# A's third and fourth tiles on normalised h, and another choice of units in fp16 parts

**Profile.** One profiled execution on the slowest core, in us unless ns is written; L12 is line 12 of the kernel. 1 busy time (PEld: TensorE's weight loads), 2 busy tenths in 40 slices (PEclk: granted clock), 3 DMA queues, 4 the chain that ended last, 5 costly groups with the idle time before them and its releaser, 6 DMA issues.

```text
span 217.8 us, 7497 instructions; the slowest of 8 cores (215.6 to 217.8 us)
## 1 busy us (share of the span) xinstructions
PE 205.0 (94%) x2542; PEld 201.8 (93%) x2542; DVE 173.3 (80%) x392; ACT 144.5 (66%) x308; POOL 59.4 (27%) x109
## 2 busy tenths in 40 slices
PE   7999999999999899989979999999999999989960
PEld 7989999999999899979979998999999999989960
DVE  1456689799985894998379999999999997899504
ACT  4204768899556566566708697898988996997330
POOL 3012335999710500000020022322123232023300
PEclk9999999999999999999999999999999999999998
DMA  5999999999999999999999999999999999980002
GB/s 117 276 315 337 340 322 342 348 340 340 343 336 336 337 310 309 339 337 336 340 348 321 336 312 301 310 339 322 343 334 342 339 334 349 337 299 7 3 0 102
DMA packets 10261, 64.10 MB, mean 294 GB/s; under 512 B 1264, under 2 KB 1776, under 8 KB 2928
## 3 DMA queue, kind: packets, MB, share of 16 engines
q1 hardware_dynamic: 10080, 63.42, 87.6%
q10 hardware_dynamic: 144, 0.21, 0.3%
HBM read 62.89 MB, written 0.73 MB: 292 GB/s over the span
## 4 chain that ended last, share of the span: by engine, by line
PE 81%; DVE 6%; issue 5%; ACT 3%; POOL 2%; DVEq 1%; ACTq 0%; POOLq 0%
PE banks L563 34%; PE banks L587 14%; PE banks L582 14%; PE banks L583 14%; PE sums L623 3%; POOL root_col L497 2%; ACT w_hi L736 2%; ACT sums L882 1%; PE sums L606 1%; DVE merged L1120 1%; DVE w_lo L959 1%; DVE f_conv L1253 1%; DVE picked L928 0%; DVE sums L1248 0%; DVE merged L1281 0%
## 5 line engine op out<-in xcount | busy, mean ns | idle before, releaser
L959 DVE SCALAR_TENSOR_TENSOR w_lo<-w_ring,w_hi 128x1024 f16<-128x1024 f32 x75 | 90.9, 1231 | 6.0 <-ACT w_hi L736 6.0
L736 ACT ACTIVATE w_hi<-w_ring 128x1024 f16<-128x1024 f32 x75 | 77.0, 1044 | 5.8 <-DMA w_ring<-weights 5.8
L582 PE MATMUL banks<-h_hi,w_hi 128*128 128x138 f16 (+2 forms) x424 | 57.0, 223 | 1.0 <-DVE h_lo L1149 0.8
L583 PE MATMUL banks<-h_lo,w_hi 128*128 128x138 f16 (+2 forms) x424 | 57.0, 222 | 0.0
L582 PEld LDWEIGHTS banks<-h_hi,w_hi 128*128 128x128 f16 x424 | 40.9, 97 | 2.2 <-issue 1.9
L583 PEld LDWEIGHTS banks<-h_lo,w_hi 128*128 128x128 f16 x424 | 41.1, 97 | 0.2
L587 PE MATMUL banks<-h_hi,w_lo 128*128 128x138 f16 (+2 forms) x424 | 35.1, 223 | 0.4 <-issue 0.2
L513 POOL TENSOR_TENSOR conv_a<-conv_a,tap_product 128x148 f32<-128x148 f32 x55 | 28.8, 545 | 12.3 <-ACT tap_product L768 8.8
L528 POOL TENSOR_TENSOR act_lo<-f_act,act_hi 128x136 f16<-128x136 f32 x21 | 16.4, 782 | 53.7 <-ACT act_hi L889 53.7
L563 PE MATMUL banks<-h_norm,w_ring 128*128 128x138 f32 (+1 forms) x240 | 28.7, 282 | 0.0
L587 PEld LDWEIGHTS banks<-h_hi,w_lo 128*128 128x128 f16 x424 | 27.5, 97 | 1.0 <-issue 0.9
(11 more groups left out here) (119 smaller groups left out, 270.6 us busy)
## 6 DMA issues: line engine op xcount, KB each, us to landing
w_ring<-weights SPq DMA_DIRECT2D x57, 1024.0 KB, 14.4
w_ring<-w_quarters SPq DMA_DIRECT2D x4, 256.0 KB, 6.5
w_ring<-w_halves SPq DMA_DIRECT2D x2, 512.0 KB, 8.8
g_and_x<-x_first SPq DMA_DIRECT2D x1, 340.0 KB, 3.3
g_and_x<-x_second SPq DMA_DIRECT2D x1, 336.0 KB, 4.8
par<-params SPq DMA_DIRECT2D x1, 295.0 KB, 10.3
y_t<-merged SPq DMA_DIRECT2D x1, 204.0 KB, 2.0
y_t<-merged ACTq DMA_DIRECT2D x1, 204.0 KB, 2.2
```

Of the source, the lines that this page charges most:

```text
L582: pe.matmul(bank(n, width), rounded, hi(k), start=k == 0, stop=False)
L583: pe.matmul(bank(n, width), rounded, lo(k), start=False, stop=False)
L736: act.activation(w_hi[:, q % PIECE_RING, :], raw_piece(q), ACT.Copy, scale=W_SCALE).then_inc(w_hi_done, 1)
L959: dve.scalar_tensor_tensor(w_lo[:, q % PIECE_RING, :], raw_piece(q), W_SCALE, w_hi[:, q % PIECE_RING, :], ALU.mult, ALU.subtract).then_inc ...
```

**Timings so far.**

| | before |
|---|---|
| median of 3 runs | 220.08 us (219.71 to 220.20) |
| profiled execution, its own time | 219.3 us |
| its span on the slowest core | 217.8 us (cores 215.6 to 217.8) |
| TensorE busy | 205.0 us (94%) |
| VectorE busy | 173.3 us (80%) |
| ScalarE busy | 144.5 us (66%) |
| GpSimd busy | 59.4 us (27%) |
| weights from HBM | 63.4 MB, at about 335 GB/s until 192 us |

**Computes.**

```python
h = rms_norm(x, norm1_g)
z = h @ w_in
a_val, a_gate, b_g, c_g, b_val, gates = split(z)     # 512 | 512 | 512 | 512 | 512 | 2 x 1024
u = a_val * sigmoid(a_gate)
u = causal_dwconv(u, st_a, dw_a)                     # 31 taps
u = silu(layer_norm(u + b_dw_a, ln_a_g, ln_a_b))     # over the 512 channels
y_a = u @ w_a_out
v = causal_dwconv(c_g * b_val, st_b, dw_b)           # 3 taps
y_b = (b_g * v) @ w_b_out
g_a, g_b = split(sigmoid(gates + b_gate))
x = x + (g_a * y_a + g_b * y_b) @ w_o
h = rms_norm(x, norm2_g)
f_gate, f_val = split(h @ w_up)
x = x + (silu(causal_dwconv(f_gate, st_f, dw_f)) * f_val) @ w_down
y = rms_norm(x, final_g)
```

**Change tried.** A's tiles 2 and 3 are computed on normalised h, kept now in all 168 columns; their gate goes from PSUM through one sigmoid on ScalarE. Tile 3 of A is computed in fp16 parts. Of B only tile 1 is (before: tiles 0 and 1), of the merge gates GB the last three are (before: none). The pieces in fp16 parts ahead of GA are eight instead of six. GpSimd keeps all 31 taps of conv tile 2; VectorE had the last five. The placing of taps, products and pieces changes with it.

```diff
-SPLIT_B = 2
-SPLIT_GB = 0
+NORMED_A, SPLIT_A = (2, 3), (3,)
+SPLIT_B = (1,)
+SPLIT_GB = 3
 SPLIT_MERGE = 7
...
-A_UNITS = []
-B_UNITS = [unit(j) for j in range(SPLIT_B) for unit in (BC, BV, BG)]
+A_UNITS = [unit(j) for j in SPLIT_A for unit in (AG, AV)]
+B_UNITS = [unit(j) for j in SPLIT_B for unit in (BC, BV, BG)]
 GB_UNITS = [GB(m) for m in range(KD - SPLIT_GB, KD)]
...
-LOWERED_BEFORE_GATE = [[], [], [], [0, 1]]
-LOWERED_BEFORE_U = [[], [], [], [2, 3]]
-B_AFTER_GATES = B_FIRST + min(6, len(B_UNITS))
-B_BESIDE = [[q for q in range(B_AFTER_GATES + 3 * j, B_AFTER_GATES + 3 * j + 3) if q < GB_FIRST] for j in range(KB)]
+ROUNDED_BESIDE_B = [[(2, 3), (0, 4)], [], [], []]
+LOWERED_BEFORE_CV, LOWERED_BEFORE_Q = [[2], [], [], []], [[3, 4], [], [], []]
 WO_ROUNDED_BESIDE_YA = [[], [4], [], [5], [], [], [], []]
...
-POOL_AHEAD, DVE_AHEAD = 14, 8
-TAPS_BEFORE_GATE, TAPS_BEFORE_U, TAPS_BEFORE_CV = [0, 0, 0, 3], [0, 0, 3, 0], [0, 0, 4, 8]
+POOL_AHEAD, DVE_AHEAD = 14, 12
+TAPS_BEFORE_U = [0, 0, 3, 3]
+TAPS_BEFORE_CV = [2, 4, 4, 6]
 TAPS_BETWEEN_B = 2
...
 CONV_POOL, CONV_DVE = (0, 2), (1, 3)
-HANDED_AT = 26
+HANDED_AT = 31
...
 PRODUCTS = 6
+PRODUCTS_AMONG_A = [4,0,6,4]
 PRODUCTS_BESIDE_B, PRODUCTS_BESIDE_GB = 9, 3
...
-        h_hi = sbuf("h_hi", [P, KD, W_CV], F16)
-        h_lo = sbuf("h_lo", [P, KD, W_CV], F16)
+        h_hi = sbuf("h_hi", [P, KD, W_ALL], F16)
+        h_lo = sbuf("h_lo", [P, KD, W_ALL], F16)
         kept = sbuf("kept", [P, N_STATES])
...
             h_raw = mixer_sbuf("h_raw", [P, KD, W_ALL])
-            h_norm = mixer_sbuf("h_norm", [P, KD, W_CV])
+            h_norm = mixer_sbuf("h_norm", [P, KD, W_ALL])
             conv_a = mixer_sbuf("conv_a", [P, KA, 2 * CONV_SEG])
...
                     if n in SPLIT_UNITS:
-                        split_unit(n, width, lambda k: h_hi[:, k, c0 - C_CV:], lambda k: h_lo[:, k, c0 - C_CV:])
+                        split_unit(n, width, lambda k: h_hi[:, k, c0:], lambda k: h_lo[:, k, c0:])
                     else:
-                        unit(n, lambda k: h_norm[:, k, c0 - C_CV:], width)
+                        unit(n, lambda k: h_norm[:, k, c0:], width)
...
                 unit(AV(1), raw, W_ALL)
-                for j in range(2, KA):
-                    unit(AG(j), raw, W_ALL)
-                    unit(AV(j), raw, W_ALL)
-                pe.wait_ge(h_norm_done, 2)
-                pe.wait_ge(h_hi_done, 2)
-                pe.wait_ge(h_lo_done, 2)
+                for j in NORMED_A:
+                    if j == NORMED_A[0]:
+                        pe.wait_ge(h_norm_done, 2)
+                    if j == SPLIT_A[0]:
+                        pe.wait_ge(h_hi_done, 2)
+                        pe.wait_ge(h_lo_done, 2)
+                    normed_unit(AG(j), 0, W_ALL)
+                    normed_unit(AV(j), 0, W_ALL)
                 for j in range(KB):
...
                     act.wait_ge(*evacuated(AG(j)))
-                    if j >= 2:
-                        act.wait_ge(gate_rs_done, j - 1)
                     act.activation(gate_sig[:, j % 2, :], gate_in[:, j % 2, :], ACT.Sigmoid).then_inc(gate_done, 1)
+                def sigmoid_normed(j):
+                    act.wait_ge(unit_done, AG(j) + 1)
+                    act.wait_ge(gate_rs_done, j - 1)
+                    act.activation(gate_sig[:, j % 2, :], bank(AG(j), W_ALL), ACT.Sigmoid,
+                                   scale=unscale(AG(j))).then_inc(evacuated(AG(j))[0], 1)
...
                 sigmoid_gate(1)
-                conv_a_products(3)
-                sigmoid_gate(2)
-                conv_a_products(4)
+                conv_a_products(PRODUCTS_AMONG_A[0])
+                sigmoid_normed(2)
+                conv_a_products(PRODUCTS_AMONG_A[1])
                 round_weights(0)
                 round_weights(1)
-                conv_a_products(2)
+                conv_a_products(PRODUCTS_AMONG_A[2])
+                sigmoid_normed(3)
+                conv_a_products(PRODUCTS_AMONG_A[3])
                 round_weights(2)
-                sigmoid_gate(3)
-                for q in range(3, B_AFTER_GATES):
-                    round_weights(q)
-                    if q > 4:
-                        conv_a_products(1)
                 for j in range(KB):
...
                                    scale=unscale(BC(j))).then_inc(evacuated(BC(j))[0], 1)
-                    for q in B_BESIDE[j]:
+                    for ahead, q in ROUNDED_BESIDE_B[j]:
+                        conv_a_products(ahead)
                         round_weights(q)
-                    conv_a_products(PRODUCTS_BESIDE_B)
+                    conv_a_products(PRODUCTS_BESIDE_B - sum(ahead for ahead, _ in ROUNDED_BESIDE_B[j]))
...
                     a, b = H_HALVES[half]
-                    dve.tensor_tensor(h_norm[:, a:b, :], h_raw[:, a:b, C_CV:], rows(rs1[:, C_CV:], b - a),
+                    dve.tensor_tensor(h_norm[:, a:b, :], h_raw[:, a:b, :], rows(rs1[:, :], b - a),
                                       ALU.mult).then_inc(h_norm_done, 1)
...
                     dve.wait_ge(unit_done, AG(j) + 1)
-                    if j >= 2:
-                        dve.wait_ge(gate_done, j - 1)
                     dve.tensor_tensor(gate_in[:, j % 2, :], bank(AG(j), W_ALL), rs1[:, :],
...
                         normalise_h(1)
-                    elif j < 3:
-                        lower_h(j - 1)
+                    else:
+                        lower_h(0)
                     dve.wait_ge(gate_done, j + 1)
...
                                       ALU.mult).then_inc(gate_rs_done, 1)
-                    for q in LOWERED_BEFORE_U[j]:
-                        lower_weights(q)
-                    conv_a_taps(TAPS_BEFORE_U[j])
                     if j == 0:
...
+                def normed_u(j):
+                    dve.wait_ge(*evacuated(AG(j)))
+                    gated_u(j, gate_sig[:, j % 2, :], unscale(AV(j)))
...
                 raw_gate_u(0)
-                for j in range(1, KA):
-                    for q in LOWERED_BEFORE_GATE[j]:
+                raw_gate_u(1)
+                lower_h(1)
+                conv_a_taps(TAPS_BEFORE_U[2])
+                lower_weights(0)
+                normed_u(2)
+                lower_weights(1)
+                conv_a_taps(TAPS_BEFORE_U[3])
+                normed_u(3)
+                for j in range(KB):
+                    for q in LOWERED_BEFORE_CV[j]:
                         lower_weights(q)
-                    conv_a_taps(TAPS_BEFORE_GATE[j])
-                    raw_gate_u(j)
-                for q in range(4, B_AFTER_GATES):
-                    lower_weights(q)
-                for j in range(KB):
                     conv_a_taps(TAPS_BEFORE_CV[j])
...
                             conv_a_taps(1)
+                    for q in LOWERED_BEFORE_Q[j]:
+                        lower_weights(q)
                     dve.wait_ge(unit_done, BG(j) + 1)
...
                                              ALU.mult, ALU.mult).then_inc(evacuated(BG(j))[0], 1)
-                    for q in B_BESIDE[j]:
-                        lower_weights(q)
```

**Outcome.** Run time went up by 0.86%.

| | before | after |
|---|---|---|
| median, 8 runs each | 220.14 us | 222.18 us |
| ratio after / before | | 1.0086 (95% interval 1.0048 to 1.0123) |
| profiled span, slowest core | 217.8 us | 219.8 us |
| TensorE / VectorE busy | 205.0 / 173.3 us | 204.0 / 176.0 us |
| ScalarE / GpSimd busy | 144.5 / 59.4 us | 146.9 / 66.4 us |

A forecast was written before the change was run, and what follows sets the result against it. From 14 to 69 us TensorE was taken as full and carrying the chain of waits, VectorE having to keep up. Centring 0.4 to 0.5 us earlier, perhaps a little more later: 220.1 - 0.7 = 219.4 us, 218.5 to 220.7 in 8 of 10 cases.

The forecast's parts named there:

- TensorE has about 1.0 us less to do: 14 to 69 us: A's fourth tile in fp16 parts saves 1.04 us; B's lost tile +1.28, three merge-gate units -1.28 us.
- VectorE is about even in work: VectorE gains two weight pieces (2 x 1.22 us) and wider h, loses four gate multiplications and five taps.
- Three pieces, of the merge gates, come behind B, each waiting for ScalarE's rounding: Three of VectorE's pieces now follow B, each waiting for ScalarE's rounding between conv products; no separate size given.
- The sum over A's channels ends near 66.5 us, just ahead of TensorE's 67.2: VectorE's sum, ending at 64.9 us before, ends near 66.5 us, before TensorE wants it at 67.2 us.
- Five taps less are 1.4 us less for VectorE: VectorE loses five conv taps, priced at 0.28 us each (7.35/26).
- The low half of the first GA piece comes between the sum and the centring: This 1.22 us VectorE piece ends near 68.2 us, mean in at 67.4; centring comes 0.4 to 0.5 us earlier, not 1.0.
- Strongest way to the other side: ScalarE delivers three gate pieces late, taps end after 68 us, TensorE stands: 220.9 us; slower by over 0.2%: 0.19.
- Later phases pass the norm's time on, perhaps with a little more: Phases after the layer norm follow its chain, passing on its 0.4 to 0.5 us gain; total taken off 0.7 us.

**Why the prediction was wrong.**

The change made the kernel 1.9 us slower (ratio 1.0086, interval 1.0048 to 1.0123), where 0.7 us faster was forecast. The main cause is VectorE's late end of A's conv: it finished the sum over A's channels 4.4 us later than before (start at 69.5 against 65.1 us, medians of the cores), TensorE stood 1.3 us for it, and the layer norm's chain behind it came 1.9 us later. It was late because VectorE stood 2.4 us, in three waits, for ScalarE's rounding of the merge gates' pieces, and because twelve taps were left at the end that each waited for the one before. With eleven of VectorE's taps moved into its waits before the low halves of the three merge gates in fp16 parts, and nothing else changed, the ratio was 1.0016 (0.9991 to 1.0041): 0.70 of the 0.86% came back.

Point by point:

- *TensorE has about 1.0 us less to do.* In busy time it has: 205.0 to 204.0 us. But it did not arrive: YB starts only 0.3 us earlier, for TensorE waited 0.5 to 0.9 us on every core for the low half of a piece of B, and TensorE was ready for the mean at 68.7 us, as before. The forecast held B to be even (+1.28 us for one tile less in parts, -1.28 for three gates more) and didn't look whether B's three pieces would be there in time. With ScalarE's last four products for GpSimd among A's units cut to one, and the taps moved as above, the wait was gone on all cores and YB started at 62.8 us, 1.2 us ahead of the kernel before.
- *VectorE is about even in work.* It was, to 2.7 us (173.3 to 176.0 us busy). Its end moved by 4.4 us, which busy time doesn't show.
- *Three pieces, of the merge gates, come behind B, each waiting for ScalarE's rounding.* Seen rightly: VectorE stood 0.60, 0.91 and 0.90 us before them. The forecast gave these waits no price of its own.
- *The sum over A's channels ends near 66.5 us, just ahead of TensorE's 67.2.* This is the step that failed. The forecast moved the sum's end by 1.6 us (64.9 to 66.5); it moved by 4.4 us, to 69.8 (start at 69.5), with TensorE ready at 68.7. The term that was mis-sized is that of VectorE's taps, all priced at 0.28 us, which is the pace of taps of two tiles that alternate. The change put tile 1 twelve taps ahead of tile 3, not eight, and took away the five taps of tile 2 that alternated with the last of tile 3. So twelve taps of tile 3 followed a tap of their own tile, where four had, and each of them, needing the one before, took 0.48 us: 8 x 0.20 = 1.6 us of the 2.8 that were missed. With six left alone instead of twelve the sum came 1.6 us earlier and the ratio fell to 1.0039. The price stood in the trace of the kernel before: a run of five taps of tile 3 took 2.29 us at 58.95 us, beside 26 alternating ones in 7.35 us. The other 1.2 us no run assigns, for the forecast doesn't say how it counted to 66.5; the 2.4 us of waits for the rounding are large enough to hold them. On core 3, behind B the three pieces and their waits took 6.0 us, and the nine taps fewer behind B saved only 1.0 us, where 2.5 would follow from 0.28 us each.
- *Five taps less are 1.4 us less for VectorE.* They were worth 0.5 us: given back to VectorE, they moved the sum by no more, as they fill the gaps between lone taps (part of the 1.6 us above).
- *The low half of the first GA piece comes between the sum and the centring.* Right: the forecast put the centring 1.0 us behind the mean's start (68.2 against 67.2 us), and it came 1.1 us behind, where it was 0.5 us before. TensorE then waited 0.3 us for the total of the variance, which it had not done before.
- *Strongest way to the other side: the taps end after 68 us, TensorE stands before the mean, 220.9 us.* This is what happened (the last tap ended at 68.7 us on core 3), with the lone taps, which it did not name, beside the waits for ScalarE as its reason. It put the loss at 0.8 us; 1.9 us was measured.
- *Later phases pass the norm's time on, perhaps with a little more; the sum takes off 0.7 us.* Only 0.4 to 0.5 us of that had rows behind it. They passed the loss on (1.9 us at x_hat, 2.2 us in the median span). They did not pass on a gain: with the taps moved and B's wait removed as well, x_hat came 1.2 us ahead of the kernel before, and the ratio was 0.9999 (0.9971 to 1.0027). 0.6 us of it went between x_hat and the last merge and 0.6 us in the FFN. With no gate in fp16 parts x_hat came 0.7 us ahead of the changed kernel, and the ratio, from two runs, was 1.0127 (1.0078 to 1.0175), where 1.0086 stands for the changed kernel. So this step was not borne out for gains, and whether 219.4 us would have come with VectorE in time is not shown. What lengthens those phases is open.

**What to carry to other kernels.**

Price an instruction on an in-order engine by what stands before it: alternating updates of two accumulators and a run of updates of one had different paces here (0.28 and 0.48 us), and both were in the trace. When work is moved away from an engine, ask whether it was filling gaps, and look at where that engine's last result is wanted, not at its busy time. Where an instruction will wait for another engine, put independent work ahead of it; that order alone was worth 0.70% here. A gain read at one point of the trace is not yet a gain at the end: the best of these kernels was 1.2 us ahead at the norm and level in time.

**What the runs showed of the hardware.**

- A VectorE tap (128x148, float32, accumulator in PSUM) whose input is the tap before took 0.48 us from start to start, and 0.28 us where two accumulators alternated. Every tap here sets a semaphore and waits for that of the last tap of its own tile; what differs is whether that is the tap just before, and this cost 0.20 us each time. The Trainium skill's "VectorE: DVE Perf Modes", section "The DRAIN you can't avoid", says that in a row of eight copies a semaphore after each cost nothing over one at the end. No run here leaves the semaphores out; what the taps show is the price of the wait.
- Two low halves (128x1024, two inputs in SBUF) took 2.96 us while GpSimd added with both inputs in SBUF, and 2.35 us where GpSimd's additions were stretched in their stead. "SBUF — State Buffer" of the Trainium skill, section "SBUF: two separate sides", calls the port pair that the two engines share an exclusive lock, which the one that starts first, a VectorE instruction with two SBUF inputs or a GpSimd instruction that reads SBUF, holds for all of its length while the other is blocked. The traces agree in that the two lengthen each other: in the changed kernel both sides did (1.48 us for a low half, 0.77 us for each of seven additions), in the other mainly GpSimd (3.09 us for two additions). They don't show which held the pair when.
- A wait of TensorE of 1.9 to 2.1 us was followed on four of eight cores by a granted clock near half (0.56 over 71 to 73 us on core 0) and 24 records in 4.66 us instead of 3.07; four other cores had waits of 1.86 to 1.89 us and kept the full clock, as did all cores behind waits of 1.3 us. Before the wait the engine had been busy throughout (2.00 of 2.00 us from 66 to 68 us on core 0, granted clock 1.00). On that core the lower clock cost 1.6 us on top of the 2.1 us of the wait.
